# Reordering work around the state-space branch of a two-block transformer kernel

### Which function is being tuned?

```python
h  = modulate(rmsnorm(x, norm1_g), mod[0], mod[1]);  hc = modulate(rmsnorm(ctx, norm1_g), modc[0], modc[1])
u  = split(h @ w_in);  uc = split(hc @ w_in)         # m: q k v o, a: q k v, s: z x b c, rows of gates, gate_pre (g2)
y_m = mlstm_mixer(u[0:4], uc[0:4], ...)              # 4 heads; convolution + silu on q and k
y_a = diff_attention(u[4], u[5], u[6], uc[4], ...)   # 4 heads ("aq", "ak", "av")
y_s = ssd_mixer(u[7], u[8], u[9], uc[7], ...)        # 8 heads, both directions; skip, silu(z) gate, norm
x  = x + mod[2] * ((sum of sigmoid(gate_pre)_i * (y_i @ w_i)) @ w_out)
h2 = modulate(rmsnorm(x, norm2_g), mod[3], mod[4])
x  = x + mod[5] * conv_ffn(h2, ...)
```

### What was edited?

It reorders five programs and computes the same. TensorE: two gate projections ahead of each `s_sum_pair` instead of three, two, two and one; `aq0` moves from before the last `s_sum_pair` to behind it. ScalarE: the upper part of g2_10 moves from the m stage to behind `s_exps(0)`; the last two `s_out` copies go ahead of the square root of the m branch. VectorE: convolutions 4 to 7 (those of mq) move behind the copy of the modulation columns and two small operations on them; the skip and gate of the s branch go ahead of the scaling of the m heads. GpSimd: the lower part of g2_10 is made in head 1 instead of head 0, and the wait for all eight `s_weights` ahead of aq1 is gone. The places of the upper parts of g2_8 to g2_15 follow.

```diff
-                      (tiles_between(("g2", 8), ("g2", 15)), (21, 18, 25, 21, 18, 22)),
+                      (tiles_between(("g2", 8), ("g2", 15)), (21, 18, 22)),
...
             s_rows(1)
-            between = {0: (8, 9, 10), 1: (11, 12), 2: (13, 14), 3: (15,)}
             for n in range(4):
-                for i in between[n]:
-                    split_project(f"g2_{i}", None, *lat_parts)
-                    if i < 14:
-                        s_rows(i - 6)
-                if n == 3:
-                    split_project("aq0", None, *lat_parts)
+                for a in range(2):
+                    split_project(f"g2_{8 + 2 * n + a}", None, *lat_parts)
+                    if n < 3:
+                        s_rows(2 * n + 2 + a)
                 s_sum_pair(n)
...
-            for n in range(1, 4):
+            for n in range(4):
                 split_project(f"aq{n}", None, *lat_parts)
                 if n == 1:
                     memory_turn()
...
-                weight_upper(AT[("g2", 3 + i)])
+                if i < 7:
+                    weight_upper(AT[("g2", 3 + i)])
...
             s_exps(0)
+            weight_upper(AT[("g2", 10)])
             for hd in range(8):
...
+            s_out(6)
+            s_out(7)
+
+
             act.wait_ge(S("m_squares"), 8)
             act.activation(m_roots, m_square_sums, ACT.Sqrt, scale=1.0 / 128, bias=eps).then_inc(S("m_roots"), 1)
-            s_out(6)
-            s_out(7)
...
             for i in range(4):
                 conv(i)
-            for i in range(4, 8):
-                conv(i)
             mod_copy(24, 48, 0, 3)
             dve.wait_ge(S("mod_ready"), 3)
             modulated_gain(2, 32, 0, "norm2")
             link(dve.tensor_scalar(mhalf, modc[:, 16:24, 0], 0.5, None, ALU.mult))
+            for i in range(4, 8):
+                conv(i)
...
+            dve.wait_ge(S("s_out"), 8)
+
+            for f in range(4):
+                link(dve.scalar_tensor_tensor(out=ys[:, f, :], in0=sx[:, f, T:TT], scalar=v("sskip", f), in1=ys[:, f, :],
+                                              op0=ALU.mult, op1=ALU.add))
+            dve.tensor_tensor(ys, ys, sz, ALU.mult).then_inc(S("ys_done"), 1)
+
+
             dve.wait_ge(S("m_roots"), 1)
             link(dve.reciprocal(m_inverses, m_roots))
             heads_ = m_heads.rearrange("p k h v -> p (k h) v")
             dve.tensor_tensor(heads_, heads_, m_inverses.unsqueeze(2).broadcast_to([P, 8, P]), ALU.mult)\
                .then_inc(S("m_scaled"), 1)
-            dve.wait_ge(S("s_out"), 8)
-
-            for f in range(4):
-                link(dve.scalar_tensor_tensor(out=ys[:, f, :], in0=sx[:, f, T:TT], scalar=v("sskip", f), in1=ys[:, f, :],
-                                              op0=ALU.mult, op1=ALU.add))
-            dve.tensor_tensor(ys, ys, sz, ALU.mult).then_inc(S("ys_done"), 1)
...
             for hd in range(8):
                 for d in range(2):
                     causal("s", 2 * hd + d, d, d)
-                if hd == 0 or 1 < hd < 7:
-                    t = AT[("g2", 9 + hd if hd else 10)]
-                    weights_lower(t, t)
+                if 0 < hd < 7:
+                    weights_lower(AT[("g2", 9 + hd)], AT[("g2", 9 + hd)])
             pool.wait_ge(S("s_masked"), 16)
-            weights_lower(AT[("aq", 0)], AT[("aq", 0)])
-            pool.wait_ge(S("s_weights"), 8)
-            weights_lower(AT[("aq", 1)], AT[("g2", 18)])
+            weights_lower(AT[("aq", 0)], AT[("g2", 18)])
```

### What does the profiler show before the change?

One profiled execution on the slowest core, in us unless ns is written; L12 is line 12 of the kernel. 1 busy time (PEld: TensorE's weight loads), 2 busy tenths in 40 slices (PEclk: granted clock), 3 DMA queues, 4 the chain that ended last, 5 costly groups with the idle time before them and its releaser, 6 DMA issues.

```text
span 1275.3 us, 24245 instructions
## 1 busy us (share of the span) xinstructions
PE 1215.8 (95%) x9052; PEld 1137.3 (89%) x9052; DVE 837.7 (66%) x1146; ACT 632.1 (50%) x1008; POOL 534.4 (42%) x283
## 2 busy tenths in 40 slices
PE   6999998998999999999999999998899898999998
PEld 6999998976888999999999888977677798999998
DVE  6888875865964577776555843688737685655555
ACT  5444445616651554444435545566417535555553
POOL 0354336632451534334535644478430473232331
PEclk9999998999999999999989999999999998999999
DMA  8677863433333457777504323233212254555553
GB/s 318 234 262 283 281 216 104 149 116 117 116 100 118 163 199 248 279 278 266 181 32 149 125 90 133 84 100 99 83 67 100 83 165 133 185 181 183 186 182 105
DMA packets 58095, 207.03 MB, mean 162 GB/s; under 512 B 6576, under 2 KB 8240, under 8 KB 57776
## 3 DMA queue, kind: packets, MB, share of 16 engines
q1 hardware_dynamic: 49824, 177.23, 40.6%
q0 software_dynamic: 6912, 25.17, 5.4%
q10 hardware_dynamic: 1296, 3.74, 0.8%
HBM read 205.07 MB, written 1.05 MB: 162 GB/s over the span
## 4 chain that ended last, share of the span: by engine, by line
PE 79%; DVE 8%; ACT 4%; issue 4%; POOL 3%; DMA 1%; DVEq 0%; SPq 0%; POOLq 0%; ACTq 0%
PE psum L609 22%; PE psum L610 21%; PE psum L611 21%; PE psum L949 2%; POOL own_parts L2786 2%; PE psum L620 1%; POOL high L2869 1%; PE psum L622 1%; PE psum L621 1%; DMA low<-stream 1%; PE psum L743 1%; DVE parts L2074 1%; PE psum L897 1%; PE psum L663 1%; PE psum L634 1%
## 5 line engine op out<-in xcount | busy, mean ns | idle before, releaser
L609 PE MATMUL psum<-parts 128*128 128x256 f32 x1584 | 452.1, 285 | 17.3 <-DVE parts L2074 9.9
L610 PE MATMUL psum<-parts 128*128 128x256 f32 x1584 | 450.7, 285 | 0.0
L611 PE MATMUL psum<-parts 128*128 128x256 f32 x1584 | 450.6, 284 | 0.0
L609 PEld LDWEIGHTS psum<-parts 128*128 128x128 f32 x1584 | 306.8, 194 | 18.5 <-issue 15.7
L2794 POOL TENSOR_TENSOR parts<-low,parts 128x1024 fp32r<-128x1024 f32 x60 | 158.4, 2640 | 362.4 <-ACT parts L1429 362.4
L610 PEld LDWEIGHTS psum<-parts 128*128 128x128 f32 x1584 | 306.9, 194 | 0.0
L611 PEld LDWEIGHTS psum<-parts 128*128 128x128 f32 x1584 | 306.6, 194 | 0.0
L1429 ACT ACTIVATE parts<-low 128x1024 fp32r<-128x1024 f32 x198 | 207.9, 1056 | 177.8 <-DMA low<-stream 177.0
L2786 POOL TENSOR_TENSOR own_parts<-low,parts 128x1024 fp32r<-128x1024 f32 x76 | 188.0, 2487 | 197.3 <-ACT parts L1498 197.1
L2074 DVE TENSOR_TENSOR parts<-low,parts 128x1024 fp32r<-128x1024 f32 x138 | 164.8, 1218 | 23.3 <-ACT parts L1429 22.0
L611 PE MATMUL psum<-scratch_parts,own_parts 128*128 128x256 f32 (+1 forms) x496 | 150.2, 303 | 0.0
(11 more groups left out here) (355 smaller groups left out, 2198.2 us busy)
## 6 DMA issues: line engine op xcount, KB each, us to landing
low<-stream SPq DMA_DIRECT2D x334, 512.0 KB, 3.5
high<-conditioning POOLq DMA_DIRECT2D x48, 512.0 KB, 5.1
high<-wuq ACTq DMA_DIRECT2D x1, 1152.0 KB, 11.0
low<-x SPq DMA_DIRECT2D x4, 256.0 KB, 5.8
high<-ctx ACTq DMA_DIRECT2D x1, 1024.0 KB, 5.7
out<-low SPq DMA_DIRECT2D x8, 128.0 KB, 1.8
low<-cst ACTq DMA_DIRECT2D x1, 850.5 KB, 5.4
low<-vec ACTq DMA_DIRECT2D x1, 157.5 KB, 5.8
```

Of the source, the lines that this page charges most:

```text
L609: pe.matmul(out, w_hi[:, cols_], x_hi, start=start, stop=False, **kw)
L610: pe.matmul(out, w_hi[:, cols_], x_lo, start=False, stop=False, **kw)
L611: return pe.matmul(out, w_lo[:, cols_], x_hi, start=False, stop=stop, **kw)
```

### How fast was the old version?

| what | value |
|---|---|
| time, median of 3 runs | 1277.97 us (1277.03 to 1282.25) |
| the profiled execution | 1277.03 us, span 1275.3 us, mean granted TensorE clock 0.978 |
| TensorE matmul (PE) busy | 1215.8 us, 95% of the span |
| VectorE (DVE) busy | 837.7 us, 66% |
| ScalarE (ACT) busy | 632.1 us, 50% |
| GpSimd (POOL) busy | 534.4 us, 42% |
| chain that ended last | PE 79%, DVE 8%, ACT 4%, issue 4%, POOL 3%, DMA 1% |

### What did the forecast say?

The prediction took TensorE, busy for 95% of the span, to bound the kernel. It summed +3.1 us at the convolutions and -0.5 us at the heads to about +2.5 us and forecast 1280.2 us, range 1275.0 to 1284.5.

### What happened to the run time?

Run time went up by 0.53%.

The changed kernel takes 1286.28 us (median of 7 runs, 1284.36 to 1289.61) against 1279.11 us for the kernel before beside it: a ratio of 1.0053, with a 95% interval of 1.004 to 1.0065. It is slower by 6.8 us (0.0053 x 1279). The forecast was 1280.2 us, with a range that ended at 1284.5.

What follows compares the result with a forecast made beforehand.

Steps and rivals of the forecast that it cites:

- the size of this term: mq convolutions: modulation operations run ahead of convolution 4, so TensorE stands about 3.1 us longer at the third mq projection.
- The forecast gain of 0.5 us at the state-space heads: State-space heads' stage: waits that go and come, with aq0 behind the last sum, put at 0.5 us gained.
- The sum as written: Whole kernel: +3.1 us at the convolutions and -0.5 us at the heads, about +2.5 us.
- step 1: TensorE, busy for 95% of the span: its work stays as it is, so only its waits can move.
- The heads' chain over VectorE, ScalarE and GpSimd keeps its length: Heads' stage: this chain sets when each sum may start, is not shortened, and the last sum starts when it did.
- 3.0 us for aq0: End of the heads' stage: aq0 still has to follow the last sum, costing 3.0 us.
- 2.7 us for the squares: s branch: squares come earlier, the skip no longer standing behind the m heads' scaling, so this 2.7 us wait should go.
- the late row of head 4: Heads' stage: row reaches VectorE late, chain put off 4 to 5 us, about 1287 us; slower by over 0.5%: 0.10.
- The first sum of two heads waits about 4 us: Heads' stage: 0.43 us wait before, plus one projection of about 3.0 us taken from ahead of it.
- the 5.6 us: Around the heads: TensorE's waits for lower parts of weights, 5.6 us, go; waits on the heads' weights replace them.

### Why was the prediction wrong?

The main cause is the convolutions of mq that the change puts behind the modulation operations on VectorE. That edit alone, made to the kernel before, cost 5.6 us of the change's 6.8 us (ratio 1.0044, interval 1.0023 to 1.0066, against 1.0053); with that edit alone undone, the changed kernel took as long as the kernel before (0.9999, 0.9971 to 1.0027). The step of the prediction that failed in the main is the size of this term: 3.1 us were forecast, and TensorE lost 6.5 us there. The forecast gain of 0.5 us at the state-space heads failed too. (The sum as written, 1277.97 + 2.5, gives 1280.5 us and not the 1280.2 forecast; this matters little.)

The steps of the prediction, in turn:

1. *TensorE's work does not change, so only its waits can move.* Half right. The matmuls are the same 9052, but a wait also changed how fast the next matmuls ran: behind a wait of 4.86 us the third mq projection took 5.20 us at a granted clock of 0.55, against 3.10 us at 1.00 before. The prediction priced no clock in its sum.
2. *The modulation operations hold up convolution 4, which frees the accumulator bank for the third mq projection, and nothing gives the time back; 3.1 us.* The mechanism was right and the term mis-sized. TensorE's stretch from the mq projections to the scores of the first m head grew by 6.5 us. The forecast took the lengths of the two modulation operations from where they stood before, 0.72 + 2.34 us. These were no lengths of theirs but what was left of a GpSimd operation: the 0.72 us one began 1.70 us into a lower part on GpSimd and ended with it. In the new place both began just after one had begun, and took 2.30 + 2.27 us; TensorE's wait for convolution 4 grew from 0.26 to 4.86 us, by 4.6. With one of the two moved away the wait was 2.55 us, and the moved operation, begun while no lower part ran, took 0.16 us. The other 2 us of the stretch are the clock of step 1. That nothing up to the heads gives the time back was right: with the convolutions moved alone, the stage of the heads took 136.87 us, as before.
3. *The heads' chain over VectorE, ScalarE and GpSimd keeps its length, so the last sum starts when it did; the stage gains 0.5 us.* This failed, and the 0.5 us were not worked out: 3.0 us for aq0 less 2.7 us for the squares is a loss of 0.3. The stage from those scores to the last ak projection took 140.71 us against 136.92, 3.8 us more, and the last sum came 48.8 us behind the rows of head 1, against 45.1 us before. The rows of heads 4 and 6 now stand behind the first and second sum and a projection, and VectorE waited 1.7 and 2.5 us for them; the prediction named the late row of head 4 as the way to about 1287 us, but kept it out of the sum. That the kernel came near that time is mostly luck: with these rows put ahead of the sums it was no faster by the times (ratio 1.0051, 1.0026 to 1.0076), and most of the loss arose at the mq projections. GpSimd, freed of a wait, ran lower parts beside the last head's weights, whose last step took 3.18 instead of 1.22 us. With the rows put ahead of the sums, GpSimd's wait put back and the convolutions put back as well, the last sum came 44.7 us behind the rows of head 1.
4. *The first sum of two heads waits about 4 us, the waits for lower parts go, and waits on the heads' weights take their place.* Right: 3.75 us at the first sum (the prediction's own terms, 0.43 + 3.0, give 3.4), none left of the 5.6 us, 11.3 us on the heads' weights.
5. *aq0 behind the last sum costs 3.0 us, and the 2.7 us wait for the squares goes against it.* Right: the squares are no longer waited for, and from the last sum to the last ak projection it was 38.72 us before and 38.77 us after.

What stays open is what the heads' stage costs by itself. With the chain to the last sum restored, the stage still took 140.1 us; TensorE then waited 3.46 us for the scaling of the m heads, which the change put behind the skip. In six profiled executions with the new order of this stage, whole or in part, it took 138.0 to 141.1 us, and 136.9 us in two with the old one. The clock has a part in this that no run separates: over the stage the mean granted clock was 0.98 in the two with the old order and in the shortest of the six, and 0.94 to 0.96 in the others. The changed kernel and the one with one modulation operation moved, whose programs for this stage are the same, differ by 2.7 us in it. The times of whole runs, with the convolutions put back, allow anything from 0.29% faster to 0.27% slower for the rest of the change; with the chain restored as well, the kernel was 0.10 to 0.38% slower than the kernel before.

### What carries over to other kernels?

Before something is moved ahead of an operation, look for who waits for that operation: a wait of 0.26 us on a row says that it has no slack left, and what was put ahead of it here was paid in full, 4.6 us, and with some 2 us more in clock. A duration read where an operation stands now is not its price elsewhere; look at what the neighbouring engine does at its start and its end. And a wait that is taken off one engine should be checked for what that engine then runs beside.

### What did the runs show of the hardware?

Two VectorE operations of 128x8 elements that read and write only SBUF took what was left of a GpSimd operation on 128x1024 that was running when they began. In the changed kernel they began 0.09 and 0.11 us behind the start of one of about 2.35 us and took 2.30 and 2.27 us, ending within 0.04 us of its end; before, one began 1.70 us into such an operation and took 0.72 us; begun while none ran, one took 0.16 us. Not every small operation does this: before, the reciprocal of 128x8 elements took 0.20 us in the middle of a lower part on GpSimd. The convolution steps of 128x510, which read one operand from PSUM, took 0.74 to 0.75 us whether or not a lower part was running when they began. It goes the other way too: GpSimd's masks of 128x512 took 0.62 us alone or beside VectorE operations that read from PSUM, and about 1.5 us where they met VectorE's 128x1024 operations on SBUF.

The Trainium skill, page "SBUF — State Buffer", section "SBUF: two separate sides", states that VectorE and GpSimd share a pair of SBUF ports by an exclusive lock, held for the whole instruction by whichever starts first; on VectorE's side this concerns operations in a mode with two ports and, against a GpSimd operation that reads SBUF, operations with two SBUF inputs. The trace agrees: 2.30 us for 8 columns that began 0.09 us after a lower part, and 1.22 against 3.18 us for one 128x1024 step without and with GpSimd beside it.
